# Router on the unscaled residual, token scaling on GpSimd: a two-layer GLA, attention and expert kernel on one core

**Profile.** One profiled execution on the slowest core, in us unless ns is written; L12 is line 12 of the kernel. 1 busy time (PEld: TensorE's weight loads), 2 busy tenths in 40 slices (PEclk: granted clock), 3 DMA queues, 4 the chain that ended last, 5 costly groups with the idle time before them and its releaser, 6 DMA issues.

```text
span 2363.5 us, 42206 instructions
## 1 busy us (share of the span) xinstructions
PE 1940.9 (82%) x17422; PEld 1053.5 (45%) x17422; DVE 461.0 (20%) x1180; ACT 530.2 (22%) x1070; POOL 313.8 (13%) x607
## 2 busy tenths in 40 slices
PE   5999999999993899997787399999995657845662
PEld 3444455544441455554443244455784324422331
DVE  3113333410023111110000512334213000000002
ACT  2053334300003222221121205334202101101111
POOL 0110000000001333332222200000000212211112
PEclk8999999999996999998998599999998879877776
DMA  9986211132336499899996855121585999999982
GB/s 324 341 281 197 102 41 37 36 125 71 144 158 266 170 406 405 338 405 408 407 409 276 225 178 208 42 72 36 196 308 195 358 414 407 411 412 417 415 342 67
DMA packets 163816, 593.79 MB, mean 251 GB/s; under 512 B 33628, under 2 KB 36116, under 8 KB 147060
## 3 DMA queue, kind: packets, MB, share of 16 engines
q1 hardware_dynamic: 117492, 501.70, 54.7%
q0 software_dynamic: 25408, 48.43, 6.0%
q10 hardware_dynamic: 20800, 41.94, 5.0%
HBM read 558.86 MB, written 36.85 MB: 252 GB/s over the span
## 4 chain that ended last, share of the span: by engine, by line
PE 61%; DMA 25%; SPq 5%; DVE 4%; issue 2%; ACT 1%; POOL 1%; DVEq 0%; POOLq 0%; ACTq 0%
DMA units<-in_w 21%; PE ps L531 20%; PE ps L534 14%; PE ps L814 9%; SPq L423 5%; PE ps L823 5%; PE ps L513 3%; PE ps L543 2%; PE ps L637 2%; DMA units<-in_w_ada 1%; PE ps L654 1%; PE ps L587 1%; PE ps L578 1%; PE ps L608 1%; DMA dispatched<-units,choice_slots 1%
## 5 line engine op out<-in xcount | busy, mean ns | idle before, releaser
L814 PE MATMUL ps<-units,expert_block 128*32 128x256 f32 x7808 | 485.2, 402 | 131.7 <-DMA units<-in_w 118.9
L531 PE MATMUL ps<-units 128*128 128x512 f32 (+1 forms) x1408 | 476.6, 501 | 13.6 <-ACT units L979 8.2
L814 PEld LDWEIGHTS ps<-units,expert_block 128*32 128x32 f32 x7808 | 260.5, 115 | 328.9 <-issue 190.5
L534 PE MATMUL ps<-units 128*128 128x512 f32 x800 | 369.2, 601 | 0.0
L531 PEld LDWEIGHTS ps<-units 128*128 128x128 f32 x1408 | 269.3, 192 | 218.6 <-issue 192.8
L823 PE MATMUL ps<-units,expert_block 128*32 128x256 f32 x3904 | 260.7, 412 | 87.0 <-DMA units<-in_w 87.0
L1516 POOL DMA_DIRECT2D expert_out<-output_blocks x256 | 127.1, 497 | 720.7 <-DVE output_blocks L1433 681.9
L534 PEld LDWEIGHTS ps<-units 128*128 128x128 f32 x800 | 143.4, 190 | 159.9 <-issue 157.6
L823 PEld LDWEIGHTS ps<-units,expert_block 128*32 128x32 f32 x3904 | 124.5, 117 | 192.7 <-DMA units<-in_w 98.0
L1504 POOL DMA_INDIRECT dispatched<-units,choice_slots x12 | 11.6, 965 | 1074.7 <-DVE choice_slots L1415 1071.7
L1511 POOL DMA_DIRECT2D token_blocks<-dispatched x288 | 143.0, 500 | 62.0 <-issue 26.6
(11 more groups left out here) (169 smaller groups left out, 1252.1 us busy)
## 6 DMA issues: line engine op xcount, KB each, us to landing
units<-in_w SPq DMA_DIRECT2D x128, 2048.0 KB, 25.5
units<-in_w SPq DMA_DIRECT2D x32, 4096.0 KB, 41.3
units<-in_w_in SPq DMA_DIRECT2D x26, 2048.0 KB, 7.9
units<-in_w_ada ACTq DMA_DIRECT2D x20, 2048.0 KB, 11.2
token_blocks<-dispatched POOLq DMA_DIRECT2D x288, 32.0 KB, 6.4
units<-in_w_ada SPq DMA_DIRECT2D x4, 2048.0 KB, 18.2
units<-in_w_bo_gla SPq DMA_DIRECT2D x4, 2048.0 KB, 9.1
units<-in_w_out SPq DMA_DIRECT2D x4, 2048.0 KB, 7.8
```

Of the source, the lines that this page charges most:

```text
L531: mm = nc.tensor.matmul(ps[:, i, 0:N], w[:, k, i * P:(i + 1) * P], src[:, k, 0:N], start=(k == 0), stop=(k == kk - 1), skip_group_check=True)
L534: mm = nc.tensor.matmul(ps[:, BANK[cix, i], :], hTs[l][:, k, i * P:(i + 1) * P], w[:, k, :], start=(k == 0), stop=(k == kk - 1), skip_grou ...
L814: mm = nc.tensor.matmul(ps[32 * q:32 * q + 32, 1 + half, 0:2 * P].rearrange("s (w n) -> s w n", w=2), xbT[:, k % 2, k // 2, :], WG[e % 2][ ...
```

**Starting point.**

| | before |
|---|---|
| time, median of 3 | 2365.05 us |
| profiled execution's own time | 2365.1 us |
| its span | 2363.5 us |
| PE busy | 1940.9 us (82%) |
| DVE busy | 461.0 us (20%) |
| ACT busy | 530.2 us (22%) |
| POOL busy | 313.8 us (13%) |
| chain that ended last | PE 61%, DMA 25%, SPq 5%, DVE 4%, issue 2%, ACT 1%, POOL 1% |
| HBM | 252 GB/s over the span |

**Computes.**

```python
def rmsnorm(x, w):
    xf = x.astype(jnp.float32)
    y = xf * lax.rsqrt(jnp.mean(xf * xf, axis=-1, keepdims=True) + EPS)
    return (y * w.astype(jnp.float32)).astype(x.dtype)

def moe_ffn(h, w_router, b_router, w1, w3, w2):
    aff = jax.nn.sigmoid(h.astype(jnp.float32) @ w_router.astype(jnp.float32))
    sel = aff + b_router.astype(jnp.float32)
    # best group of 4 by the sum of its two largest sel; top 2 of sel inside it;
    # their aff, normalised, are the weights
    ...
    return (jax.nn.silu(xb @ w1[e]) * (xb @ w3[e])) @ w2[e]   # per block of an expert's tokens, then combined

# in the layer:
x = x + mx[:, 2] * yx
hx = rmsnorm(x, norm2_w[l]) * (1.0 + mx[:, 4]) + mx[:, 3]
y = moe_ffn(tokens, w_router, b_router, w1[l], w3[l], w2[l])
```

**Modification.** The second norm's factors are separated. The router's weights are multiplied by the per-channel scale (`wr1`, one set for each stream), and multiply the residual `xTs` itself, right behind the output projection. The per-channel shift becomes one number per expert and stream (`moved`), by 32 (layer 0) or 16 (layer 1) small matmuls of `wr` with the modulation's columns, behind the norm's sum and ahead of the meeting. VectorE multiplies the logits by `inverse`, and the sigmoid adds `moved`. The tokens for the experts are multiplied by `inverse` on GpSimd, and scaled and shifted in ScalarE's shift instruction, behind the sigmoid. The transpose of the affinities goes ahead of the transposes of the tokens.

```diff
+        moved = E[:, 128:130]
+        wr1 = E[:, 256:512].rearrange("p (s k e) -> p s k e", s=2, k=KT)
@@ TensorE
                 for k in range(KT):
                     gemm_tile(chunk_index(l, "wo", k // 4), k % 4)
+                pe.wait_ge(r_w, l + 1)
+                for k in range(KT):
+                    pe.wait_ge(acc_free["dve"], EVAC[chunk_index(l, "wo", k // 4), k % 4][1])
+                    for i in range(NQ):
+                        mm = nc.tensor.matmul(ps[32 * i:32 * i + NE, 4, 0:P], wr1[:, i // 2, k, :], xTs[l][:, k, i * P:(i + 1) * P],
+                                              start=(k == 0), stop=(k == KT - 1), skip_group_check=True)
+                mm.then_inc(r_lg, 1)
                 norm_sum(2 * l + 1, TQ)
+                for k in range(KT):
+                    for i in range(NQ):
+                        mm = nc.tensor.matmul(ps[32 * i:32 * i + NE, 6, 0:2], wr[:, k, :], mod[:, l, :, 24 + k],
+                                              start=(k == 0), stop=(k == KT - 1), skip_group_check=True)
+                mm.then_inc(r_c, 1)
                 meet(pe, met_at(l, "merge"))
-                pe.wait_ge(s_rw, 32)
+                pe.wait_ge(r_aff, l + 1)
+                turn(ps[:, 0, P:2 * P], affT).then_inc(r_aT, 1)
                 for k in range(KT):
                     pe.wait_ge(n_sh, NH0[2 * l + 1] + (k + 1) * (TQ // SEQ))
-                    for i in range(NQ):
-                        mm = nc.tensor.matmul(ps[32 * i:32 * i + NE, 0, 0:P], wr[:, k, :], h2Ts[l][:, k, i * P:(i + 1) * P],
-                                              start=(k == 0), stop=(k == KT - 1), skip_group_check=True)
-                mm.then_inc(r_lg, 1)
...
-                    if i == 0:
-                        pe.wait_ge(r_aff, l + 1)
-                        turn(ps[:, 0, P:2 * P], affT).then_inc(r_aT, 1)
@@ ScalarE
                             nc.scalar.activation(norm_h(n)[:, k, a:b], norm_h(n)[:, k, a:b], ACT.Identity,
-                                                 bias=mod[:, l, s, row * 8 + k:row * 8 + k + 1]).then_inc(n_sh, 1)
+                                                 bias=mod[:, l, s, row * 8 + k:row * 8 + k + 1],
+                                                 scale=s1[:, l, 1, s, k:k + 1] if n % 2 else 1.0).then_inc(n_sh, 1)
...
-                norm_shift(2 * l + 1, TQ, l, 3)
-
                 load_table(5 + l, ACT.Sigmoid)
-                act.wait_ge(r_lg, l + 1)
+                act.wait_ge(r_rms, l + 1)
                 for i in range(NQ):
                     g = slice(32 * i, 32 * i + NE)
-                    ins = nc.scalar.activation(affT[g, :], ps[g, 0, 0:P], ACT.Sigmoid)
+                    ins = nc.scalar.activation(affT[g, :], affT[g, :], ACT.Sigmoid, bias=moved[g, i // 2:i // 2 + 1])
                 ins.then_inc(r_aff, 1)
+                norm_shift(2 * l + 1, TQ, l, 3)
@@ VectorE, at the start of the gate stage
+                dve.wait_ge(s_rw, 32)
+                for s, _, _ in streams(l):
+                    ins = nc.vector.tensor_tensor(wr1[:, s], wr[:], s1[:, l, 1, s, :].rearrange("p (k a) -> p k a", a=1).to_broadcast([P, KT, NE]),
+                                                  ALU.mult)
+                ins.then_inc(r_w, 1)
@@ VectorE, behind the meeting
                 nc.vector.memset(affT, 0.0)
-                norm_inverse(2 * l + 1, TQ)
-                norm_scale(2 * l + 1, TQ, lambda s, k: s1[:, l, 1, s, k:k + 1])
+                dve.wait_ge(r_c, l + 1)
+                nc.vector.tensor_copy(moved, ps[:, 6, 0:2])
+                dve.wait_ge(n_root, 2 * l + 2)
+                nc.vector.reciprocal(inverse[:, 0:TQ], root[:, 0:TQ]).then_inc(r_inv, 1)
+                dve.wait_ge(r_inv, l + 1)
+                dve.wait_ge(r_lg, l + 1)
+                for i in range(NQ):
+                    g = slice(32 * i, 32 * i + NE)
+                    ins = nc.vector.tensor_tensor(affT[g, :], ps[g, 4, 0:P], inverse[g, i * P:(i + 1) * P], ALU.mult)
+                ins.then_inc(r_rms, 1)
@@ GpSimd
+                TQ = NQ * P
+                pool.wait_ge(r_inv, l + 1)
+                for k in range(KT):
+                    nc.gpsimd.tensor_tensor(h2Ts[l][:, k, 0:TQ], xTs[l][:, k, 0:TQ], inverse[:, 0:TQ], ALU.mult).then_inc(n_h, TQ // SEQ)
                 pool.wait_ge(r_slot, l + 1)
```

More of the change, by code:

```diff
@@ L273, in build @@
             "root", "silu", "gated", "out_turned", "turned_copied_act", "turned_copied_dve"))
-        r_lg, r_aff, r_aT, r_nat, r_natc, r_sel, r_rank, r_slot = (sem("route_" + n) for n in (
-            "logits", "affinities", "affinities_turned", "turned", "copied", "selection", "ranks", "slots"))
+        r_rms, r_w, r_inv, r_c, r_lg, r_aff, r_aT, r_nat, r_natc, r_sel, r_rank, r_slot = (sem("route_" + n) for n in (
+            "logits_scaled", "weights_scaled", "inverse", "shift", "logits", "affinities", "affinities_turned", "turned", "copied", "selection", "ranks", "slots"))
         moe = [{n: sem(f"{n}_{l}") for n in (
```

**Forecast.** The prediction took the routing's path to each layer's first scatter, needing slots and turned tokens, to pass shifts through to the end. Layer 0 +1.5 to +4 and layer 1 -1.5 made about +2: 2367.0 us, range 2362.0 to 2373.0.

**Outcome.** Change in run time: +0.28%.

The changed kernel took 2372.42 us, the median of 13 runs (2367.7 to 2380.61), against 2365.43 for the kernel before, also 13 runs (2362.99 to 2370.41). The ratio is 1.0028, 95% interval 1.0020 to 1.0037: slower by 0.28%, about 6.6 us.

A forecast was written before the change was run, and what follows sets the result against it.

The forecast's parts named there:

- likeliest class: Whole kernel: time within 0.2% of the kernel before, chance 0.60; faster had 0.15, slower 0.25.
- GpSimd's products: Routing: eight 128x512 products start behind the reciprocal at 727.6, 1.0 us each, so layer 0's tokens are scaled at 735.9.
- layer 0 loses 1.5 to 4 us: Layer 0, routing to first expert block: later slots and later last copy sum to +1.5 to +4 us.
- a way that was named: Layer 0: the later last copy holds the next expert's weights back where the DMA engines are 93% busy.
- the last copy 5 us later: Layer 0, copy of the turned tokens: ends 5 us later, behind tokens scaled at 735.9 and shifted at 736.8.
- TensorE's router passes on raw tokens and on the shift delay the meeting by 3.8 us: Layer 0, before the meeting: raw-token passes +1.0, shift passes some 3.5 us against a 0.7 us root; 723.9 instead of 720.1.
- the affinities reach VectorE 3.6 us earlier: Layer 0 routing: after reciprocal, small scalings and sigmoid, affinities at VectorE at 730.1, 3.6 us earlier.
- the slots come 1.4 us later: Layer 0: rank matmuls stand behind the token transposes, so slots come at 746.6 instead of 745.2.
- the ranks stand behind the transposes: Layer 0, TensorE's order: rank matmuls follow the token transposes, whose fourth tile waits for the first copy.
- layer 1 gains 1.5 us: Layer 1, half the tokens: ranks at 1813.3 instead of 1815.28, -2; with later weight loads in the scatters' way -1.5.
- its own sum: Both layers: layer 0 +1.5 to +4 and layer 1 -1.5, taken together as about +2, giving 2367.0 us.
- The way to 2373 us: Strongest way to slower: GpSimd's product takes 1.6 us, layer 0's tokens another 5 us later, layer 1's gain gone.

The follow-up runs named there:

- the three altered versions of the changed kernel: Changed kernel with layer 0's 4 MB load waiting for the transposes: 2366.8 us; with that load behind the scatters: 2362.26 us; with products back on VectorE: 2372.6 us.
- the altered kernel before: Kernel before the change, with layer 0's 4 MB load of expert weights moved behind the landing of the scatters: 2359.52 us, ratio 0.9976.

**Why the prediction's range held and its likeliest class did not.**

The prediction had no change as the likeliest case, 2367.0 us with a range of 2362 to 2373, and 0.25 for slower by over 0.2%. Measured were 2372.42 us and a ratio of 1.0028 (1.0020 to 1.0037): inside the range near its upper end, and slower than the likeliest case.

Distances below are counted from the issue of the token store, which puts the residual aside in DRAM and is the first thing that follows the meeting of the engines at the end of a layer's merge stage.

**The main cause of the loss.** In layer 0 the experts' tokens are ready later, and a 4 MB load of expert weights, which overwrites the buffer they are turned from, waits for them. It is issued 3.5 us later. The DMA engines idle for 4 us (share 0.00 from 741 to 745 us, where the kernel before had 0.52) and then carry the load and the scatters of the tokens together, so that the last scatter took 14.03 us to land instead of 9.76, and the first expert block starts 3.77 us later. With that load waiting for TensorE's transposes instead of ScalarE's copies, the changed kernel took 2366.8 us and the 3.8 us were back. With the load put behind the scatters in both kernels, the changed one took 2362.26 us and the one before 2359.52, so the gap in ratio fell from 0.0028 to 0.0008, and the gap at the first expert block from 3.8 us to 1.6.

**What makes the tokens late.** The prediction named GpSimd's products alone; two limits meet. ScalarE's scale-and-shift pass starts 6.4 us after the token store's issue instead of 4.1, since it now stands behind the sigmoid, and takes 8.18 us instead of 6.49: 4.0 us in all. Each instruction took 584 ns instead of 492, as its scale is now read from memory as its shift is. The Trainium skill, "ScalarE: Activation LUTs", in the section "What ACT_TABLE_LOAD costs", says that each per-partition pointer operand adds about 93 ns; the 92 ns here agree. GpSimd's last product ends 13.5 us after the store, and ScalarE's last two instructions follow it, so that the pass ends at 14.6. With the products moved from GpSimd back to VectorE the tokens were scaled 3.8 us earlier, and the pass still ended within 0.2 us of where it had; the kernel took 2372.6 us. A kernel with a faster ScalarE pass and GpSimd's products as they are was not run.

**The forecast that layer 0 loses 1.5 to 4 us.** It lost 3.77, and by a way that was named: the later last copy holds the next expert's weights back while the DMA engines are busy. That the size came out is in part luck. The forecast had the last copy 5 us later, 3.8 of it from a later meeting of the engines, and the meeting did not move. The copy came 3.5 us later all the same, by GpSimd's product, put at 1.0 us where it took 1.26, and by ScalarE's pass, whose later start and longer instructions the forecast put at nothing.

**The forecast that TensorE's router passes on raw tokens and on the shift delay the meeting by 3.8 us.** This step failed. Both groups of 64 passes were put at 3.5 us, from 64 passes of the kernel before that took 3.45 us. Those ran at a mean granted clock of 0.54, behind a wait of 2.64 us; the same 64 passes with 32 weight columns took 1.95 us elsewhere in that trace (from 1378.65 us, at a clock of 1.00). The new passes follow the output projection at a clock of 1.00. They took 1.94 us, of which all but nothing fell into time that TensorE had idled, and 0.67 us, which ran beside the square root.

**The forecast that the affinities reach VectorE 3.6 us earlier.** They came 6.6 us earlier, since the meeting had not moved. Selection then lost 4.3 us of it, a thing that the prediction had not in it: four additions of VectorE that read two operands from SBUF took 1.17 to 1.31 us beside GpSimd's products, and 0.18 to 0.22 before. A reduction beside them kept its 0.25 us. The Trainium skill, "GPSIMD Engine Reference", in the section "Specifications", says that the two engines share their SBUF interfaces and contend where a VectorE instruction has two SBUF inputs; the trace agrees. It cost no time in layer 0: VectorE had chosen by 738.67, and TensorE was turning tokens until 740.73, when the rank matmuls began.

**The forecast that the slots come 1.4 us later.** They came 0.6 us earlier against the store in the profiled execution. That is no firm gain: the first scatter was issued 24.8, 25.9 and 26.1 us after the store in the three altered versions of the changed kernel, and 25.5 and 25.0 in the kernel before and its altered version. TensorE idled 7.8 us ahead of the transposes, which took 5.1 to 6.6 us at a mean granted clock of 0.72 to 0.55; before, the router's matmuls ran there. That the ranks stand behind the transposes in TensorE's order was right.

**The forecast that layer 1 gains 1.5 us.** This step failed as well; hardly any gain was there. The first scatter did come 1.3 us earlier against the store (16.5 us behind it instead of 17.9), but the first expert block only 0.3 us (38.06 instead of 38.35), and the way from the store to the weight load that follows that block was 48.43 us instead of 47.40. In the three altered versions of the changed kernel it was 46.87, 48.15 and 47.08, in the altered kernel before 47.49: no difference that stands out of the spread. Three things took the gain. The transposes, which in the kernel before follow the router's matmuls and now follow an idle time, became slower. After, and then before:

```profile
1819.42 3.65 PE L515 MATMUL ps<-constants,units 128*128 128x128 f32 x16 [4.31 <-ACT units L987]
```

```profile
1808.48 1.38 PE L513 MATMUL ps<-constants,units 128*128 128x128 f32 x8
1809.81 1.04 PE L513 MATMUL ps<-constants,units 128*128 128x128 f32 x8
```

That is 3.65 us for 16 instead of 2.42, at a mean granted clock of 0.50, the lower of its two levels, instead of 0.87, and 3.65 us in the altered versions of the changed kernel too. The last scatter took 6.43 us instead of 5.67 to land (6.33 to 7.43 in the altered versions, 5.54 in the altered kernel before). And in this execution TensorE's first block took 8.18 us instead of 6.87, at a mean granted clock of 0.58 for its first 7 us instead of 0.77; the altered versions had 6.76 to 7.97.

**What is left.** The prediction's likeliest case, 2367.0 us, lies 2 us above the kernel before, while its two layers add up to between 0 and 2.5, so it stands in the upper half of its own sum and took layer 0 at about 3.5. The measured time lies 5.4 us above it. Layer 1's missing gain is about 1.5 of that and layer 0 some 0.3; another 0.4 is the median of the kernel before, which was 2365.05 when the prediction was made and is 2365.43 over all 13 runs. The other 3 us were not isolated, so that the range held is in part luck. The way to 2373 us that the prediction named, a GpSimd product of 1.6 us, is not what happened: the product took 1.26.

**Not explained.** Layer 0's 3.8 us are less than the 6.6 of the ratio, and the other 2.8 were not isolated. With the load behind the scatters in both kernels 1.9 us were left, but the intervals of the two ratios overlap. The changed kernel also spreads wider, 12.9 us over 13 runs against 7.4, and no run shows why. The profiled execution lost some more in layer 1's merge, before the routing: the last stretch of the output projection took 29.57 us instead of 27.88, and TensorE's idle time ahead of it was 3.4 us instead of 1.0. The three altered versions of the changed kernel had 27.88 for the stretch and 1.2 to 2.2 for the idle time, so the longer stretch is taken for a feature of that one execution. What VectorE's scaling of the router's weights costs in the gate stage was not tried alone.

**What to carry to other kernels.**

Before work is moved off the critical path, list what else waits for its output: a buffer's reuse by a large load can be worth more than the step that was shortened. Here 6.6 us won on the affinities were worth nothing sure at the scatters (0.6 us in the profiled execution), and a load that was 3.5 us late took 3.8 at the first block. When a price is read from a row, read the granted clock of that row with it: 64 passes cost 3.45 us at 0.54 and 1.95 at 1.00. Where a bulk load and a small urgent transfer meet, put the load behind the transfer if it is not needed soon: that alone made the kernel before 0.24% faster.

**What the runs showed of the hardware.**

- Narrow float32 passes at four column positions, at a granted clock of 1.00: 64 with 16 weight columns and 128 columns of data took 1.94 us, 64 with 32 weight columns 1.95, so 30 ns each either way. 64 with 16 weight columns and 2 columns of data took 0.67 us, 10 ns each. At a mean clock of 0.54, 64 with 32 weight columns took 3.45 us.
- A 128x512 product of two SBUF operands took GpSimd 1.26 us, and VectorE 0.61 us (8 in 4.90).
- Four VectorE instructions in a row with two SBUF operands of 16 to 64 columns were held to about 1.2 us each while GpSimd's products of 1.26 us ran, whatever their own size. In layer 1, beside products of 0.72 us, they took 0.52 to 0.76.
- A second per-partition operand cost ScalarE 92 ns an instruction.
- The last of eight scatters landed 4.75 us after its issue with no weight load beside it, 9.76 us with a 4 MB load issued 13.5 us ahead of it, and 14.03 us with that load issued 9.5 us ahead.
- Transposes behind the router's matmuls ran at a mean granted clock of 0.87 (16 in 2.42 us), and behind 4.3 us of idle time at 0.50 (16 in 3.65 us).
